# Eight-core attention and RWKV-7 layer: 32x32 inverses used as they are, and their substitution on GpSimd alone

### What is the reference?

```python
def step(S, inp):
    w_t, k_t, v_t, r_t, kk_t, akk_t = inp
    S = (S * w_t[..., None, :]
         - jnp.einsum('zbhvk,zbhk->zbhv', S, kk_t)[..., None] * akk_t[..., None, :]
         + v_t[..., :, None] * k_t[..., None, :])
    return S, jnp.einsum('zbhvk,zbhk->zbhv', S, r_t)

_, ys = lax.scan(step, S0, xs)
```

### Which lines change?

It does three things.

1. The spreads are gone, with PX and PT. An off product or a solve of a chunk and head, before one matmul with a 128x128 weight, is now four with 32x32 weights read from INV: quarter q of the partitions is multiplied with inverse q and written to quarter q of the partitions of the same bank of PS. PE now waits for the turned inverses of the pair (`R.d_inv`) and no longer for the spreads.
2. `substitute_rest` is gone. GpSimd does all 32 columns of every pair. Its program in the scan is now only the passes of pairs 1, 2 and 3, one after the other; it waits for NT and, with pairs 2 and 3, for the pair before to have been turned.
3. The inverses of pairs 1 and 2 are turned one time step later (end of steps 8 and 20). For pairs 2 and 3 VectorE waits there for the last solve of the pair whose inverses are overwritten.

```diff
@@ -766,7 +766,6 @@
 
 
 
-SUBSTITUTED_BY_POOL = (32, 20, 16, 7)
 
 
 class Prepare:
...
@@ -1029,10 +1028,10 @@
                 pool.wait_ge(self.d_nt, p - self.first_pair + 1)
             if p > self.subs_from:
                 pool.wait_ge(self.d_inv, p - self.subs_from)
-            link(pool.memset(XS[:, :, 0:cut], 0.0))
-            link(pool.memset(XS[:, :, :].rearrange("p i c -> p (i c)")[:, 0:33 * (cut - 1) + 1:33], 1.0))
+            link(pool.memset(XS[:, :, :], 0.0))
+            link(pool.memset(XS[:, :, :].rearrange("p i c -> p (i c)")[:, 0:1024:33], 1.0))
         for j in range(j0, j1):
-            low, left = 31 - j, min(j + 1, cut)
+            low, left = 31 - j, j + 1
             t = m["TMP"][:, 0:low * left].rearrange("p (i c) -> p i c", c=left)
             link(pool.tensor_tensor(t, NT[:, j + 1:32, j].unsqueeze(2).broadcast_to((P, low, left)),
                                     XS[:, j, 0:left].unsqueeze(1).broadcast_to((P, low, left)), ALU.mult))
...
@@ -1041,26 +1040,6 @@
                 link(step)
             else:
                 step.then_inc(self.g_inv, 1)
-
-    def substitute_rest(self, dve, p, j0, j1):
-
-        m, cut = self.m, SUBSTITUTED_BY_POOL[p]
-        XS, NT = m["XS"], m["NT"]
-
-        def link(instruction):
-            self.rest += 1
-            instruction.then_inc(self.d_rest, 1)
-            dve.wait_ge(self.d_rest, self.rest)
-        if j0 <= cut < j1:
-            dve.wait_ge(self.d_nt, p - self.first_pair + 1)
-            link(dve.memset(XS[:, :, cut:32], 0.0))
-            link(dve.memset(XS[:, :, :].rearrange("p i c -> p (i c)")[:, 33 * cut:1024:33], 1.0))
-        for j in range(max(j0, cut), j1):
-            low, right = 31 - j, j + 1 - cut
-            t = m["TMP2"][:, 0:low * right].rearrange("p (i c) -> p i c", c=right)
-            link(dve.tensor_tensor(t, NT[:, j + 1:32, j].unsqueeze(2).broadcast_to((P, low, right)),
-                                   XS[:, j, cut:j + 1].unsqueeze(1).broadcast_to((P, low, right)), ALU.mult))
-            link(dve.tensor_tensor(XS[:, j + 1:32, cut:j + 1], XS[:, j + 1:32, cut:j + 1], t, ALU.add))
 
     def inverses_turned(self, dve, p):
         m = self.m
...
@@ -1261,14 +1240,8 @@
 BEGIN = [t0 + 2 * j for t0 in (0, 10, 22, 32) for j in range(NDUO)]
 STEPS_AT = {7: 6, 9: 7, 13: 8, 17: 9, 19: 10, 23: 11}
 FIRST_STEP, FIRST_RATES_AT = 6, 5
-SUBSTITUTE_AT = {1: (0, 8), 2: (14, 20), 3: (24, 31)}
+SUBSTITUTE_AT = {1: (0, 9), 2: (14, 21), 3: (24, 31)}
 TIMES = BEGIN[-1] + 8
-
-
-def substituted_at(p, t):
-
-    t0, t1 = SUBSTITUTE_AT[p]
-    return tuple(31 * (x - t0) // (t1 - t0) for x in (t, t + 1))
 
 
 def scan(nc, sem, g, m, keys, w_out):
...
@@ -1324,17 +1294,7 @@
         def applied(t):
             return [d for d in range(len(BEGIN)) if own(d) and t - BEGIN[d] == 6]
 
-        def spread(eng, d, ready):
-
-            p, u, k, pos, n = d // NDUO, d % RING, d // RING, chunks_of(d)[0], 2 * len(chunks_of(d))
-            if k:
-                eng.wait_ge(p_u[u], k)
-            bd = cst("bd").rearrange("p (b n) -> p b n", b=4)
-            for which, dst in enumerate((PX, PT)):
-                last = eng.tensor_tensor(dst[u][:, 0:n].rearrange("p g (b n) -> p g b n", b=4),
-                                         INV[:, p % 2, which, 2 * pos:2 * pos + n, :].unsqueeze(2).broadcast_to((P, n, 4, 32)),
-                                         bd.unsqueeze(1).broadcast_to((P, n, 4, 32)), ALU.mult)
-            last.then_inc(ready, 1)
+        quarters = [slice(32 * q, 32 * q + 32) for q in range(4)]
 
         with nc.Block() as block:
             @block.sync
...
@@ -1352,15 +1312,8 @@
 
             @block.gpsimd
             def _(pool):
-                for t in range(TIMES):
-                    for d in range(len(BEGIN)):
-                        if d % NDUO and max(BEGIN[d] - 2, BEGIN[d // NDUO * NDUO] - 1, 0) == t:
-                            if d > NDUO:
-                                pool.wait_ge(R.d_inv, d // NDUO)
-                            spread(pool, d, g_px)
-                    for p, (t0, t1) in SUBSTITUTE_AT.items():
-                        if t0 <= t < t1:
-                            R.substitute(pool, p, *substituted_at(p, t))
+                for p in range(1, PAIRS):
+                    R.substitute(pool, p, 0, 31)
 
             @block.scalar
             def _(act):
...
@@ -1402,7 +1355,6 @@
 
             @block.vector
             def _(dve):
-                spread(dve, 0, d_px)
                 for t in range(TIMES):
                     i = STEPS_AT.get(t)
                     if t == FIRST_RATES_AT:
...
@@ -1473,27 +1425,25 @@
                         R.decays(dve, i + 1)
                         R.scaled_keys(dve, i + 1)
                     for p, (t0, t1) in SUBSTITUTE_AT.items():
-                        if t0 <= t < t1:
-                            R.substitute_rest(dve, p, *substituted_at(p, t))
                         if t == t1 - 1:
+                            if p >= 2:
+                                d = (p - 1) * NDUO - 1
+                                dve.wait_ge(p_u[d % RING], d // RING + 1)
                             R.inverses_turned(dve, p)
-                        if t == BEGIN[p * NDUO] - 1:
-                            dve.wait_ge(R.d_inv, p)
-                            spread(dve, p * NDUO, d_px)
 
             @block.tensor
             def _(pe):
                 def off_products(d):
                     p, u, k = d // NDUO, d % RING, d // RING
-                    if d % NDUO:
-                        pe.wait_ge(g_px, d - p)
-                    else:
-                        pe.wait_ge(d_px, p + 1)
+                    if p:
+                        pe.wait_ge(R.d_inv, p)
                     if k:
                         pe.wait_ge(done[u], k)
                     for c, pos in enumerate(chunks_of(d)):
                         for h in range(2):
-                            last = pe.matmul(PS[:, bank(d), (2 * c + h) * P:(2 * c + h + 1) * P], PX[u][:, 2 * c + h], SA[:, p % 2, pos, h], start=True, stop=True)
+                            for q in quarters:
+                                last = pe.matmul(PS[q, bank(d), (2 * c + h) * P:(2 * c + h + 1) * P], INV[q, p % 2, 0, 2 * pos + h], SA[q, p % 2, pos, h],
+                                                 start=True, stop=True)
                     last.then_inc(p_zt[u], 1)
 
                 def round_(d, r):
...
@@ -1509,11 +1459,12 @@
                     last.then_inc(p_w[u], 1)
 
                 def solve(d):
-                    u, k = d % RING, d // RING
+                    p, u, k = d // NDUO, d % RING, d // RING
                     pe.wait_ge(d_w[u], 3 * k + 3)
-                    for c in range(len(chunks_of(d))):
+                    for c, pos in enumerate(chunks_of(d)):
                         for h in range(2):
-                            last = pe.matmul(head(PS[:, bank(d)], d, c, h), PT[u][:, 2 * c + h], head(W[:, u], d, c, h), start=True, stop=True)
+                            for q in quarters:
+                                last = pe.matmul(head(PS[q, bank(d)], d, c, h), INV[q, p % 2, 1, 2 * pos + h], head(W[q, u], d, c, h), start=True, stop=True)
                     last.then_inc(p_u[u], 1)
 
                 def state_map(d):
```

13 lines of the change are left out of this document (5 added, 8 removed).

### What does the profiler show before the change?

How to read it: one execution, slowest core, us unless ns; L and a number is a source line. 1 busy time by engine, 2 the same in 40 slices (tenths; PEclk the granted TensorE clock), 3 DMA queues, 4 the chain that set the end, 5 groups by cost and what they waited for, 6 DMA issues and landing times. The chain is left out here.

```text
span 678.5 us, 8563 instructions; the slowest of 8 cores (671.2 to 678.5 us)
## 1 busy us (share of the span) xinstructions
PE 525.6 (77%) x3194; PEld 455.1 (67%) x3194; DVE 463.0 (68%) x796; ACT 200.4 (30%) x419; POOL 267.2 (39%) x336
## 2 busy tenths in 40 slices
PE   5824789999999996898688486769785587659975
PEld 3624689999999875565366475668774577659832
DVE  0597932945844465866876639897779878986746
ACT  4300465233332233563143122433232311001120
POOL 0192445653550100001892399411398137822100
PEclk9855799999999998897878588677997669779979
DMA  8992021426226563010000200000000000002430
GB/s 246 338 332 66 20 94 63 113 83 192 88 78 175 165 202 108 24 46 1 0 1 0 71 1 24 24 23 1 1 1 0 1 1 1 0 1 89 160 124 31
DMA packets 15113, 50.72 MB, mean 75 GB/s; under 512 B 1504, under 2 KB 4960, under 8 KB 14048
## 3 DMA queue, kind: packets, MB, share of 16 engines
q1 hardware_dynamic: 15072, 50.18, 23.8%
HBM read 44.41 MB, written 5.77 MB: 74 GB/s over the span
## 5 line engine op out<-in xcount | busy, mean ns | idle before, releaser
L659 PE MATMUL PS<-HH,SPLIT 128*128 128x390 f32 x528 | 106.4, 333 | 9.9 <-DVE HL L545 7.7
L659 PEld LDWEIGHTS PS<-HH,SPLIT 128*128 128x128 f32 x528 | 88.1, 194 | 13.9 <-issue 9.5
L1334 POOL TENSOR_TENSOR LEFT<-INV,CST 128x512 f32<-128x512 f32 (+1 forms) x32 | 38.1, 1209 | 108.4 <-PE PS L1516 70.8
L1039 POOL TENSOR_TENSOR XS<-XS,TMP 128x112 f32<-128x112 f32 (+36 forms) x124 | 65.3, 526 | 9.7
L1037 POOL TENSOR_TENSOR TMP<-NT,XS 128x112 f32<-128x112 f32 (+36 forms) x124 | 61.8, 499 | 9.2
L1508 PE MATMUL PS<-PLACE 128*128 128x128 f32 x288 | 48.0, 317 | 16.7 <-DVE PLACE L1422 16.6
L659 PE MATMUL PS<-HL,SPLIT 128*128 128x390 f32 (+1 forms) x264 | 57.9, 328 | 0.0
L553 DVE SCALAR_TENSOR_TENSOR X<-PS,PRM,X 128x128 f32<-128x128 f32 x72 | 19.4, 343 | 54.1 <-ACT X L355 54.1
L1508 PEld LDWEIGHTS PS<-PLACE 128*128 128x128 f32 x288 | 43.5, 229 | 18.5 <-DVE PLACE L1422 18.1
L1422 DVE TENSOR_TENSOR PLACE<-PS,RH 128x512 f32<-128x512 f32 (+1 forms) x60 | 37.1, 633 | 23.5 <-PE PS L1508 21.6
L279 POOL TENSOR_TENSOR SPLIT<-WR,SPLIT 128x1024 fp32r<-128x1024 f32 x11 | 27.8, 2525 | 46.6 <-ACT SPLIT L339 46.6
(11 more groups left out here) (246 smaller groups left out, 1221.7 us busy)
## 6 DMA issues: line engine op xcount, KB each, us to landing
WR<-in_w_slots SPq DMA_DIRECT2D x27, 512.0 KB, 5.3
LEFT<-in_w_ada SPq DMA_DIRECT2D x8, 1024.0 KB, 18.2
keys<-X SPq DMA_DIRECT2D x8, 576.0 KB, 5.2
KR<-keys SPq DMA_DIRECT2D x12, 384.0 KB, 3.9
X<-in_xt SPq DMA_DIRECT2D x8, 520.0 KB, 10.5
RSTD<-in_w_ada SPq DMA_DIRECT2D x4, 512.0 KB, 4.6
LEFT<-in_w_ada SPq DMA_DIRECT2D x4, 512.0 KB, 5.1
CS<-in_consts SPq DMA_DIRECT2D x2, 512.0 KB, 12.2
```

Of the source, the lines that this page charges most:

```text
L659: m = pe.matmul(PS[:, slot_banks(n) + b, 0:hi - lo], w[:, n % 2, k, :], h[:, k, lo:hi], start=(k == 0 and term == 0), stop=(k == KD - 1 an ...
L1039: step = pool.tensor_tensor(XS[:, j + 1:32, 0:left], XS[:, j + 1:32, 0:left], t, ALU.add)
L1334: last = eng.tensor_tensor(dst[u][:, 0:n].rearrange("p g (b n) -> p g b n", b=4), INV[:, p % 2, which, 2 * pos:2 * pos + n, :].unsqueeze(2 ...
```

### How long did it take before?

| | us |
|---|---|
| median of 3 runs | 680.1 (679.36 to 680.44) |
| profiled execution: span of the slowest core (core 3) | 678.5 |
| spans of the eight cores | 671.2 to 678.5 |
| scan (382.6 to 650.3) | 267.7 |

### What did the forecast say?

In the scan VectorE was taken to bound up to 601 us, PE after. The terms 22.4 + 3.5 + 3.1 + 0.6 - 1.0 - 2.6 - 6.0 = 20.0 gave 660 us, forecast's own range 652 to 668.

### Faster or slower?

Run time went down by 4.4%.

| | us |
|---|---|
| before, median of 5 runs beside the changed kernel | 680.1 |
| after, median of 5 runs | 650.4 |
| ratio | 0.956 (0.955 to 0.958) |
| profiled execution: span before, after | 678.5, 648.1 |
| scan before, after | 267.7, 237.7 |

In some executions of every kernel the cores of one half of the chip show a lower granted clock and the time is up to 7% longer (692.6 in one of the five of after); ratios and, from the experiments on, medians leave them out. The page of the kernel after, to be read against the lines of before: busy time of each engine with its share and number of instructions, and the granted clock in 40 slices.

What follows compares the result with a forecast made beforehand.

Steps and rivals of the forecast that it cites:

- Step (3): VectorE's spreads of duos 5 and 10 go: 3.1 and 0.6 us gained; GpSimd's own spreads count as nothing.
- Step (1): VectorE's substitution columns for pairs 1 and 2 go: 22.4 us gained, all of it on the path.
- Step (2): VectorE's spread of the first duo at 382.64, which PE's first product waits for, goes: 3.5 us gained.
- Step (4): GpSimd does whole passes, 42.5 us each; no wait at pair 1's turn, just none at pair 2's; 1 us off.
- a sign of being wrong: The forecast is wrong if GpSimd needs more than 43 us for a pass.
- Step (5): Pair 3: VectorE waits for GpSimd's 40 us pass, turn 4.9 us later; spread at 603.99 gives back 2.3; net 2.6 lost.
- Step (6): Sixteen small products for four: 0.21 us more per group, 24 groups on the path at clock 0.83, 6 us lost.
- A product chain one after the other: Rivals for PE's small-product groups: chained passes, 1.76 us a group, 685 us, chance 0.15; no overlap, 3.5, 735, chance 0.06.
- More than counted: Rival: shorter holes let PE keep its higher clock longer, 8 us more gained, 650 or a little below; chance 0.08.

Runs made afterwards that it cites:

- x_nogs: Kernel before without GpSimd's sixteen spreads (two memsets each for duos 1 and 2, otherwise only signals); VectorE's spreads, shared substitution and whole products stay: 663.3 us, ratio 0.975.
- x_small_gs: Kernel before with small products, shared substitution and no VectorE spreads, but GpSimd's sixteen spreads kept in its queue, read by nobody: 671.1 us, ratio 0.990.
- x_small: Kernel before with sixteen 32x32 products for four whole ones and all spreads gone, substitution still shared with VectorE, turns as before: 660.7 us, ratio 0.973.
- x_novec: Kernel before, leaving out VectorE's columns of the substitution for pairs 1 and 2, everything else as before: 662.5 us, ratio 0.977.
- a_whole: Kernel after with each four small products replaced by one 128x128 product with the identity as weight: 645.9 us, ratio 0.953.
- a_qout: Kernel after with loops turned round, all products of a duo for one quarter, then the next quarter: 691.5 us, ratio 1.017.

### Why was the prediction right, and where it was wrong?

The direction, the place of the gain and the new wait came as forecast. The size did not: 29.7 for 20.0, which lies outside the 652 to 668 that the forecast gave for itself. Something priced at nothing brought 10 to 11 us and the largest term 5.6 too little, and the two partly cancel.

- **Step (3) failed where it says that GpSimd's spreads "count as nothing".** It looked only for waits that end on them. They cost 16.4 us in the kernel before (`x_nogs`) and 10 to 11 in one in which nobody waits for them (`x_small_gs`), because VectorE's operations beside them last up to as long as the spread. The Trainium skill, in "SBUF — State Buffer", section SBUF: two separate sides, says that VectorE and GpSimd share one pair of ports as an exclusive lock: between an operation of VectorE with two inputs in SBUF and a GpSimd instruction that reads SBUF, the one that starts first has it for its whole length and the other waits. Every long row above has two SBUF inputs, and the trace agrees: L1063 took 1.30 us beside a 1.26 us instruction of GpSimd that had started just before it, 0.41 in `x_small`. By that rule I should have gone through VectorE's rows beside each L1334 of GpSimd. The prediction had the symptom in hand: the earlier trace rows gives a mean of 1224 ns for VectorE's spreads, while those at 458.11 in the earlier trace rows took 1.29 for two. In `x_nogs` the same line reads

```profile
L1334 DVE TENSOR_TENSOR LEFT<-INV,CST 128x512 f32<-128x512 f32 x8 | 5.2, 688 | 1.1 <-PEq L95 1.1
```

- **Step (1) was too large.** Up to the NT of pair 3, `x_small` needs 162.9 us of its scan and after 147.1: 15.8 for a term of 22.4 less the 1.0 of (4), and `x_novec` alone gave 16 to 17. 3.3 us of the columns' time in the earlier trace rows were lengthening by spreads, and so are part of the point above. The rest is in what GpSimd's passes do to VectorE's other operations, 3.5 us more in this stretch (above); the 1.0 of (4) was to stand for that and was too small. 22.4 - 3.3 - 3.5 = 15.6 is near the 15.8, and "all of it is on the path" was too strong.

- **Step (2)** was right as a sum (3.5), but by `x_nogs` 2.2 of VectorE's 3.46 us were GpSimd's doing.
- **Step (4) held.** 42.7 and 43.2 us for 42.5 (the second just over the 43 that was to be a sign of being wrong), no wait at turn 1 and 0.21 at turn 2, as "just no wait" had it.
- **Step (5) held in kind.** VectorE waits 18.3, released by GpSimd. The pass took 38.2, not 40, beside an idle VectorE; the stretch up to the turn lost 3.2 instead of 4.9, and 2.5 came back behind it for 2.3. Net 0.7 lost for 2.6; both stretches also lost some of the lengthened operations.
- **Step (6) was too dear.** The four quarters run side by side, but going into and out of the small shape costs 0.12 us and not 0.21, and the whole term is 2.4 to 4.4 us by `a_whole`, not 6.0.
- **The rivals.** A product chain one after the other (1.76 or 3.5 us a group) is not there in the kernel's order. It is half there in `a_qout` (2.38), so the mechanism is real, and the loop order decides on it, which the prediction didn't weigh. Of the two rules of the Trainium skill that it named, the one in "TensorE: Matmul & The Clock Gate", section Part 3: Packing small matmuls (strictly in program order) is not what the records show: in the group of 1.01 us the products do start in program order, but four quarters' first records run ahead of their second ones, and in `a_qout` a quarter's first product starts beside the third one of the quarter before it, ahead of its fourth; nor does "TensorEngine Tiling (Array Packing)", Gotcha 1: PSUM Pressure (no two row tiles in one bank at once) hold for it, since all four write one bank. "More than counted" named 650 and gives a clock as its reason. The clock did rise, 0.80 to 0.87 and 0.79 to 0.86 in the first two stretches. But `x_small` has most of this rise (0.85, 0.85) with PE as busy as before, and 10 to 11 us of its gain are VectorE's by `x_small_gs`; in the last step, from it to after, PE's busy time falls by 9.0. Whether some of that was on the path is left open. So 650 was hit mainly for another reason than the one given, by luck.

Put together by halves, for the scan of the profiled executions: from before to `x_small` it shortens by 17.3, where the steps' terms gave 3.5 + 3.7 + 2.3 - 6.0 = 3.5. The gap of 13.8 is the 10 to 11 of `x_small_gs` and the 2.7 by which (6) was too dear (6.0 less 3.3), 13 to 14. The steps' own part comes out as well: `x_small_gs`, which has the small products and VectorE's spreads gone but GpSimd's kept, is 7.1 faster than before by its ratio (4.6 to 9.7), where 3.5 + 3.7 + 2.3 - 3.3 are 6.2. From `x_small` to after it shortens by 12.7, where 22.4 - 1.0 - 4.9 = 16.5 were forecast; the gap of 3.8 is the 5.6 of step (1), less 0.6 by which the wait at the third turn cost less and 1.2 gained behind it. The first was measured by runs of its own; the second is a reading of two traces.

### What carries over to other kernels?

An engine that nobody waits for can still be on the path: look at its neighbour's operations that are far longer than their shape asks, and see what ran beside them on GpSimd. If work is moved between two engines, price what it does to the rest of both, not just its own row: columns that leave VectorE for GpSimd lengthen what VectorE still does beside them. Small products of different quarters need to be neighbours in the program to run side by side, and idle time of one engine behind another is worth filling before it is worth shortening.

### What did the runs show of the hardware?

- An operation of VectorE between SBUF and SBUF beside a 1.26 us instruction of GpSimd lasts up to 1.2 to 1.6 us, whatever its own 0.35 to 0.55, a copy with one input too (L1453, 1.18 at 629.54 of before, 0.22 in `x_nogs`); those that read PSUM, like L1422 with 0.68 at 468.56, wholly beside a spread, are not touched.
- Beside GpSimd's short instructions (0.25 to 0.9 us) VectorE's are lengthened too, 0.94 and 0.99 us for 0.55 (L880 in after); and the pass itself takes 42.7 and 43.2 beside a busy VectorE and 38.2 beside an idle one.
- Four 32x32 products in four quarters and one bank of PS start 6 to 7 ns apart, and 16 of them take 1.01 us against 0.89 for four whole ones. In the other order the same 16 take 2.38.
- At the lower clock the small group is not dearer: from its start to the next line are 1.86 us (L1445 at 519.04 of after, at clock 0.5) and 1.87 for whole products (L1496 at 607.47 of before).
